# Order of the work in the elements whose keys VectorE turns: matrix engine, scalar engine and vector engine in the attention stage

**Trace summary.** How to read it: one execution, slowest core, us unless ns; L and a number is a source line. 1 busy time by engine, 2 the same in 40 slices (tenths; PEclk the granted TensorE clock), 3 DMA queues, 4 the chain that set the end, 5 groups by cost and what they waited for, 6 DMA issues and landing times.

```text
span 2752.5 us, 55925 instructions
## 1 busy us (share of the span) xinstructions
PE 2684.9 (98%) x24161; PEld 2578.0 (94%) x24161; DVE 1739.7 (63%) x2826; ACT 946.1 (34%) x1710; POOL 125.1 (5%) x272
## 2 busy tenths in 40 slices
PE   7999999999999999999999999999999999999998
PEld 7998999999999999999998677777999999999998
DVE  5754537777767776765521665666377777666776
ACT  5543523322222222332223555555232222222222
POOL 1010000000000000000041111110000000000000
PEclk9999999999999999999999999999999999999999
DMA  5030130011111111143255988984101111111112
GB/s 202 32 86 5 61 112 32 32 47 47 56 53 47 47 47 47 47 144 95 82 182 173 279 257 276 308 241 153 46 17 47 47 47 47 47 47 48 60 47 81
DMA packets 145411, 259.24 MB, mean 94 GB/s; under 512 B 10193, under 2 KB 112037, under 8 KB 144656
## 3 DMA queue, kind: packets, MB, share of 16 engines
q1 hardware_dynamic: 129840, 189.26, 22.2%
q0 software_dynamic: 14016, 61.88, 6.8%
q10 hardware_dynamic: 1312, 4.52, 0.5%
HBM read 227.60 MB, written 28.02 MB: 93 GB/s over the span
## 4 chain that ended last, share of the span: by engine, by line
PE 88%; DVE 5%; ACT 3%; DMA 2%; POOL 1%; issue 1%; ACTq 0%; SPq 0%; DVEq 0%; POOLq 0%
PE psum L1575 30%; PE psum L1630 18%; PE psum L484 12%; PE psum L225 11%; PE psum L1550 3%; PE psum L2598 2%; PE psum L2547 2%; PE psum L2507 2%; PE psum L2619 1%; PE psum L2532 1%; DVE smp_kt_blocks L2729 1%; PE psum L2561 1%; ACT att_scores L2688 1%; DVE att_scores L2792 1%; DMA out_v_sample<-qkv_tok 1%
## 5 line engine op out<-in xcount | busy, mean ns | idle before, releaser
L1811 DVE TENSOR_TENSOR x_res<-x_res,psum 128x544 f32<-128x544 f32 x352 | 250.5, 719 | 155.2 <-PE psum L1630 155.2
L484 PE MATMUL psum<-w_hi,h_hi 128*128 128x256 f32 x1096 | 311.5, 284 | 1.0 <-ACT qkv_tok L2093 1.0
L484 PE MATMUL psum<-w_hi,h_lo 128*128 128x256 f32 x1096 | 307.9, 281 | 0.0
L484 PE MATMUL psum<-w_lo,h_hi 128*128 128x256 f32 x1096 | 307.3, 280 | 0.0
L1630 PE MATMUL psum<-ffn_hi,ffn_unit_hi 128*128 128x272 f32 x1408 | 292.6, 289 | 1.8 <-DVE x_res L1811 1.5
L1630 PE MATMUL psum<-ffn_lo,ffn_unit_hi 128*128 128x272 f32 x1408 | 291.5, 288 | 0.0
L1630 PE MATMUL psum<-ffn_hi,ffn_unit_lo 128*128 128x272 f32 x1408 | 290.7, 288 | 0.0
L1575 PE MATMUL psum<-h_hi,ffn_unit_lo 128*128 128x272 f32 x1280 | 265.2, 288 | 0.0
L1575 PE MATMUL psum<-h_lo,ffn_unit_hi 128*128 128x272 f32 x1280 | 264.8, 288 | 0.0
L1575 PE MATMUL psum<-h_hi,ffn_unit_hi 128*128 128x272 f32 x1280 | 264.5, 288 | 0.0
L1630 PEld LDWEIGHTS psum<-ffn_hi,ffn_unit_hi 128*128 128x128 f32 x1408 | 220.7, 188 | 3.1 <-DVE x_res L1811 3.1
(11 more groups left out here) (404 smaller groups left out, 5279.1 us busy)
## 6 DMA issues: line engine op xcount, KB each, us to landing
cache_tile<-in_cache_v SPq DMA_DIRECT2D x64, 512.0 KB, 13.5
cache_tile<-in_cache_k SPq DMA_DIRECT2D x192, 128.0 KB, 5.6
w_raw<-in_w_ffn_gate SPq DMA_DIRECT2D x22, 1024.0 KB, 5.1
w_raw<-in_w_ffn_up SPq DMA_DIRECT2D x22, 1024.0 KB, 5.1
w_raw<-in_w_ffn_down SPq DMA_DIRECT2D x22, 1024.0 KB, 4.8
cache_tile<-in_cache_k SPq DMA_DIRECT2D x32, 512.0 KB, 8.3
w_raw<-in_w_in_att SPq DMA_DIRECT2D x12, 1024.0 KB, 7.1
w_raw<-in_w_in_rec SPq DMA_DIRECT2D x10, 1024.0 KB, 5.0
```

Source lines behind the costliest of these rows:

```text
L484: mm = pe.matmul(PS[0:n, bank, 0:BW], st[:, k, w:w + n], mv[slot][:, k * BW:(k + 1) * BW], start=(k == 0 and x == 0) if used is None else ...
L1811: dve.tensor_tensor(x, x, pset(dset(g, i)), ALU.add).then_inc(s_res, 1)
```

**Starting point.**

| what | value |
|---|---|
| time, median of 3 runs | 2758.44 us (2758.04 to 2760.74) |
| time of the profiled execution | 2754.26 us |
| its span in the trace | 2752.5 us |
| PE busy | 2684.9 us, 98% |
| DVE busy | 1739.7 us, 63% |
| ACT busy | 946.1 us, 34% |
| POOL busy | 125.1 us, 5% |
| granted TensorE clock, mean | 0.996 |

**Task.**

```python
def dilated_band(q, k, v, d, span):        # prompt, three patterns, combined by their softmax weights
    s = jnp.einsum('znqhd,znkhd->znhqk', qb, kc) * (Dh ** -0.5)
    s = s - alibi_slopes()[:, None, None] * (d * diff)
    ...
    p = jnp.exp(s - jnp.max(s, axis=-1, keepdims=True))
    den = jnp.sum(p, axis=-1)
    o = jnp.einsum('znhqk,znkhd->znqhd', p, vc) / den

def dilated_gather(q, kall, vall, d, span): # sample elements, keys = cache + new rows
    s = jnp.einsum('bshd,bsjhd->bhsj', q, kg) * (q.shape[-1] ** -0.5)
    ...
```

**Change tried.** In the five slots of an odd element (`tiled_first`), TensorE's order becomes: scores of n, sample tile scores, value product of n-2, then all turns; before, it was scores, four turns, remaining turns, value product, tile scores. The turns of these slots may use four PSUM banks in slots of either half of the row. ScalarE takes both exponentials first and copies the turned blocks afterwards. VectorE turns the keys of the slot right behind the row minima (and reciprocals), instead of at the end of the slot; in all odd elements this holds for the slot before the five, too.

```diff
+    def tiled_first(n):
+        b, s = sample_slot(n)
+        return b is not None and by_dve(b) and 1 <= s <= 5
+
     def scored(n, f):
         b, s = sample_slot(n)
-        if b is None or f != 3:
+        if b is None or f != (1 if tiled_first(n) else 3):
             return ()
...
     def weighed_at(n):
         b, s = sample_slot(n)
-        return 3 if b is not None and s < (6 if by_dve(b) else 5) else 1
+        return 3 if b is not None and s < 5 and not tiled_first(n) else 1
...
-                rest = () if n < 0 else (2,) if n >= NSLOT else (2, 3) if n % QT < 4 or f >= 3 else ()
+                rest = () if n < 0 else (2,) if n >= NSLOT else (2, 3) if n % QT < 4 or f >= 3 or tiled_first(n) else ()
...
-            for i in phase(n, f):
-                turn(n, i)
-            if 2 <= n and f == weighed_at(n):
-                pv(n - 2)
+            first = tiled_first(n)
+            if not first:
+                for i in phase(n, f):
+                    turn(n, i)
+                if 2 <= n and f == weighed_at(n):
+                    pv(n - 2)
             for t in scored(n, f):
                 tile_scores(b, t)
+            if first:
+                if f == 1:
+                    pv(n - 2)
+                for i in phase(n, f):
+                    turn(n, i)
             sample_pv(b, WEIGHED.get((s, f), ()))
...
-            for i in mine[0:2]:
+            cut = (0, 0) if tiled_first(n) else (2, 4)
+            for i in mine[0:cut[0]]:
                 take_act(act, n, i)
             if 0 <= n < NSLOT:
                 probs(n, 0)
-            for i in mine[2:4]:
+            for i in mine[cut[0]:cut[1]]:
                 take_act(act, n, i)
             if 0 <= n < NSLOT:
                 probs(n, 1)
-            for i in mine[4:]:
+            for i in mine[cut[1]:]:
                 take_act(act, n, i)
...
                 weigh(DB - 1)
+            if n in keys_at:
+                keys(*keys_at[n])
             for f in range(1, 5):
...
                 dve.tensor_tensor(OX[:, m // QT, (m % QT) * P:(m % QT + 1) * P], PS[:, 6, 0:P], RS[:, n % 2, :],
                                   ALU.mult).then_inc(a_ox, 1)
-            if n in keys_at:
-                keys(*keys_at[n])
```

**After the run.** New time over old: 1.0022, so close to no change.

| | kernel before | changed kernel |
|---|---|---|
| median of 22 runs each | 2758.24 us (2754.98 to 2765.68) | 2764.97 us (2758.51 to 2770.42) |
| ratio to before, 95% interval | | 1.0022 [1.0015, 1.0029] |
| span of the profiled execution | 2752.5 us | 2768.6 us |
| PE busy | 2684.9 us | 2695.0 us |
| DVE busy | 1739.7 us | 1740.7 us |

The kernel became slower by 6.7 us. So the traces show where the time goes and overstate how much it is; the medians say that.

What follows compares the result with a forecast made beforehand. A loop through the other engines was taken to bound each slot, with TensorE nearly full. Idle of 6.7, 3.0 and 1.9 us made 11.6 us; winning two thirds, 8 us, gave 2750.5 us, range 2744 to 2758.

Steps and rivals of the forecast that it cites:

- What bounds a slot: In the 20 changed slots, a loop through the other engines sets the period, 6.1 us in the slot shown; TensorE nearly full.
- the wait of 0.51 us: In the slot shown, TensorE's following scores were said to wait 0.51 us for VectorE's row minima, held up behind key transposes.
- whose inputs are ready: Tile scores and value product, given to TensorE while ScalarE takes exponentials, were claimed to have inputs ready; no separate size given.
- The size of the gain: Over the stage, mostly in the changed slots, TensorE was expected to win 8 us, about two thirds of its idle time.
- 11.6 us of idle time: TensorE's idle time over the stage by the matmuls: 6.7 us at scores, 3.0 us at turns, 1.9 us at tile scores.
- The way to the other side: Strongest case for slower: about 0.4 us more in each of 20 slots, 2766 us; slower by over 0.2% had chance 0.07.
- ScalarE's chain: Two exponentials, up to four copies, denominators, VectorE's product and next minima, becoming the longest loop at about 0.4 us a slot.

**Why the prediction was wrong.**

The prediction was 2750.5 us (2744 to 2758), faster; the kernel became slower by 6.7 us, to 2764.97 us.

- **What bounds a slot: right.** It said that a slot's period is set by a loop through VectorE (minima of the score rows, a wait of 1.16 us for ScalarE, a product, 2.36 us of key transposes, the next minima) and that moving the transposes behind the minima breaks it. In the changed kernel TensorE's wait for row minima fell from 6.7 to 0.6 us, and while key tiles were there it took 5.4 us from scores to scores where the same step had taken 6.1 us. One row was misread: the wait of 0.51 us stands before the scores at 1735.18 us, and the next ones, at 1741.32 us, did not wait.
- **The step that failed: "whose inputs are ready", with no term for the loads.** The tile scores (sample queries with a key tile), moved to the front of the slot, were said to find their inputs ready, and the sum held only waits between engines. These inputs are transposes of key tiles that come from HBM, each by four transfers of 128 KB that SyncE's queue issues at some 0.55 us each. The profile before showed no wait for them, but each group of ten tiles had one that landed only 0.5 to 1.6 us before VectorE turned it, and the DMA share was 0.94 to 1.04 in four of the stage's eight windows of 50 us. In the changed kernel VectorE waited 17.7 us for key tiles, up to 5.2 us at once, and TensorE stopped behind it for up to 7.15 us.
- **The main cause of the measured outcome: the key tiles come too late for the new order.** With the key tiles of these elements loaded by one transfer each, VectorE's wait was gone and the changed order took 2744.2 us, against 2764.97 us with the loads as they are. The order before, with the same loads, took 2744.3 us. So the whole disadvantage of 6.7 us goes with the loads. With four transfers for a tile but rows of 4 KB instead of 1 KB VectorE still waited 18.2 us and the kernel took 2762.4 us: it is the splitting into four transfers, not the length of their rows.
- **Why the split tiles are late is shown in part.** SyncE's queue needs the same 0.54 to 0.55 us for a transfer of 128 KB as for one of 512 KB, so a split tile takes four times as long to issue. The two tiles with the longest wait had been issued 9 and 14 us before they landed, though, in a stretch where GpSimd's own loads took 58% of the DMA engines. No run took those loads away.
- **The clock made the stops dearer.** Granted clock missing in the stage rose from 6.5 to 20.5 us in the profiled executions, and behind the 7.15 us stop 32 matmuls took 1.94 us instead of 1.08 us. How much of the 14 us belongs to which stop was not isolated.
- **The size of the gain was too large as well.** It counted on 8 us, two thirds of 11.6 us of idle time. With the tiles in one transfer each, an element (eight slots) without a stop gained 1.0 to 1.4 us, which would be 4 to 6 us in all; the four elements of the profiled execution gained 1.9 us together. The new order brings waits of its own (6.0 us for the transposes, 1.6 us for the sample minima, where the order before had 1.9 us), and the shortened slots are followed by one that is 3.3 us longer (5.83 against 2.55 us). The medians showed a gain of 0.1 us, with intervals of some 5 us around each.
- **The way to the other side was another one.** It named ScalarE's chain, copies behind exponentials, at 0.4 us for a slot, which gives 2766 us; that this lies near the measured 2765 us is chance. Slots whose tiles were there got shorter, and TensorE's wait for ScalarE's copies of turned blocks (3.0 us before) was gone, so that chain did not become the longest loop. A rival from the trace, TensorE's 1.5 us stop for the transposes in the first of the five slots, fell too: with that slot in the old order the kernel took 2765.8 us, and with one transfer for a tile besides 2750.6 us, slower than without it.

What stays open: the kernel before also gained 15 us from tiles loaded by one transfer each, though it never waited for a tile. In the profiled executions the gain is 10.6 us, and two things make it up: TensorE's stops marked "issue" (a wait for nothing that the profile names) fell from 10.5 us (5.9 + 3.3 + 0.6 + 0.5 + 0.2) to 3.0 us (2.2 + 0.3 + 0.3 + 0.2), and the clock missing fell from 6.5 to 3.5 us. What TensorE waits for in these stops, no row names, and no run shows why they depend on the loads.

**What to carry to other kernels.**

Before an order is tightened, ask of each input that comes by DMA how early it lands, not only whether anybody waits for it now: here the list of waits had no DMA in it, and the latest tile was 0.5 us early. Where the DMA share is near 1 in the stretch, faster slots can run into the loads, and an operation moved to the front of the tightest engine's order turns a late tile into a stop of that engine. Ask also which other queue loads at the same time. Loading a tile in one transfer instead of four was worth 15 us in the kernel before and 21 us in the changed one, and the whole reordering nothing measurable.

**What the runs showed of the hardware.**

- SyncE's queue issued transfers at 0.54 us each with 128 KB, whether their rows had 1 KB (0.55 us) or 4 KB, and at 0.55 us with 512 KB. From 1620 to 1650 us the DMA engines moved 244 and 247 GB/s at a share of 0.96 and 0.92 with four transfers for a tile, and 357 GB/s at a share of 1.03 with one. Where only SyncE's queue was at work it was 2.22 MB in 10 us at 96% against 5.03 MB in 15 us at 101%. A share near 1 is therefore not a rate.
- Two queues shared the DMA engines: when GpSimd's loads took 58% of them, transfers of 128 KB landed up to 14.3 us after their issue, against 2.3 to 4.2 us before that.
- TensorE's stops marked "issue", up to 3.9 us each, were fewer when the keys came in fewer transfers: 10.5 us in all against 3.0 us in the order before, 7.9 us against 5.4 us in the changed order.
